# Mixing weights sent four chunks later, and a quarter of their causal zeros set later on GpSimd, in a two-layer decoder trunk

### What is the reference?

```python
def sgu_mixer(h, w_in, v_gain, w_s, b_s, w_out):
    z = jax.nn.gelu(h @ w_in, approximate=False)
    u, v = jnp.split(z, 2, axis=-1)
    v = rms_norm(v, v_gain).reshape(B, nc, CHUNK, SGU_GROUPS, SGU_GROUP_DIM)   # 16 groups of 128
    w_causal = jnp.tril(w_s)                                                   # one 128 x 128 matrix per group
    s = jnp.einsum('gts,bcsgd->bctgd', w_causal, v) + b_s.T[:, :, None]
    return (u * s.reshape(B, S, SGU_WIDTH)) @ w_out
```

### What does the change do?

`MIX_AFTER` moves from chunks 8, 11, 14 and 17 to 12, 15, 18 and 21. The multiplication by `causal` becomes a function over a range of groups: groups 0 to 11 stay where all 16 were, and groups 12 to 15 are cut behind `mix_tail`, ahead of the first gate. `cut_future` does per group exactly what the loop did.

```diff
-MIX_AFTER = (8, 11, 14, 17)
+MIX_AFTER = (12, 15, 18, 21)
...
             pool.wait_ge(causal_cut, 2)
-            for g in range(GROUPS):
-                pool.wait_ge(ws_landed[g // 4], 16)
-                w = mix_w[:, g, 0:WS_COLS]
-                pool.tensor_tensor(w, w, causal[:], ALU.mult).then_inc(mix_cut, 1)
+
+            def cut_future(groups):
+                for g in groups:
+                    pool.wait_ge(ws_landed[g // 4], 16)
+                    w = mix_w[:, g, 0:WS_COLS]
+                    pool.tensor_tensor(w, w, causal[:], ALU.mult).then_inc(mix_cut, 1)
+
+            cut_future(range(GROUPS - 4))
             pool.wait_ge(vmean_ready, 1)
             pool.tensor_tensor(r_v[:, 0:2], v_mean[:, 1, 0:2], half_neg[:, 0:2], ALU.pow).then_inc(rv_ready, 1)
             pool.wait_ge(tail_mean_ready, 1)
             pool.tensor_tensor(r_tail[:], tail_mean[:, 1, :], half_neg[:, 0:TAIL], ALU.pow).then_inc(tail_root, 1)
             mix_tail()
+            cut_future(range(GROUPS - 4, GROUPS))
```

### What did one profiled run look like?

The page is one execution under the profiler, slowest core; times in us unless marked ns, Lnnn a source line. Parts: engine busy times, 40 slices in busy tenths (PEclk is TensorE's granted clock), DMA queues, the critical chain, the costliest instruction groups (busy, mean ns, idle before and its releaser), DMA issues.

```text
span 468.8 us, 7913 instructions; the slowest of 8 cores (465.2 to 468.8 us)
## 1 busy us (share of the span) xinstructions
PE 452.7 (97%) x2820; PEld 382.9 (82%) x2820; DVE 382.9 (82%) x648; ACT 308.2 (66%) x539; POOL 197.0 (42%) x219
## 2 busy tenths in 40 slices
PE   8899999998999999999999989999999999999994
PEld 7889999998999999999999989994754455545662
DVE  2778678897676999999999976588885888889993
ACT  5666568765355788887887645438652978787871
POOL 2255405666133115464564632254200167777630
PEclk9899999999999999999999999999999999999998
DMA  8999997651898887757657595754554899999990
GB/s 211 320 287 335 320 259 230 210 180 48 237 324 302 266 254 229 256 187 221 216 200 231 192 285 183 254 186 145 166 192 141 257 329 326 345 322 319 327 327 24
DMA packets 33498, 112.98 MB, mean 241 GB/s; under 512 B 3561, under 2 KB 6169, under 8 KB 33459
## 3 DMA queue, kind: packets, MB, share of 16 engines
q1 hardware_dynamic: 31104, 110.40, 73.5%
q10 hardware_dynamic: 2227, 2.03, 1.9%
q0 software_dynamic: 128, 0.05, 0.1%
HBM read 111.02 MB, written 1.45 MB: 240 GB/s over the span
## 4 chain that ended last, share of the span: by engine, by line
PE 55%; DVE 27%; issue 7%; DMA 5%; ACT 5%; SPq 0%; POOL 0%; ACTq 0%; DVEq 0%
PE ps L1355 13%; DVE w_l L923 11%; PE ps L1426 6%; PE ps L1356 6%; PE ps L1431 5%; PE ps L1433 5%; PE ps L1432 5%; DVE ff_c L1103 4%; DMA raw_a<-stream 4%; DVE ff_c L1111 3%; ACT w_h L645 3%; PE ps L1450 3%; PE ps L1452 2%; PE ps L1451 2%; DVE ff_a L1120 2%
## 5 line engine op out<-in xcount | busy, mean ns | idle before, releaser
L923 DVE TENSOR_TENSOR w_l<-raw_a,w_h 128x1024 fp32r<-128x1024 f32 x125 | 156.3, 1269 | 20.9 <-ACT w_h L645 20.7
L1355 PE MATMUL ps<-hn_s,w_h 128*128 128x392 f32 x480 | 142.0, 366 | 0.1
L645 ACT ACTIVATE w_h<-raw_a 128x1024 fp32r<-128x1024 f32 x125 | 128.6, 1050 | 10.9 <-DMA raw_a<-stream 8.4
L1356 PE MATMUL ps<-hn_s,w_l 128*128 128x196 f32 x480 | 121.1, 252 | 0.0
L1355 PE MATMUL ps<-act_s,w_h 128*128 128x392 f32 x304 | 89.1, 364 | 3.1 <-issue 1.3
L1356 PEld LDWEIGHTS ps<-hn_s,w_l 128*128 128x128 f32 x480 | 91.7, 191 | 0.0
L1355 PEld LDWEIGHTS ps<-hn_s,w_h 128*128 128x128 f32 x480 | 90.1, 188 | 0.3 <-DVE hn_s L944 0.3
L1356 PE MATMUL ps<-act_s,w_l 128*128 128x196 f32 x304 | 76.7, 252 | 0.0
L923 DVE TENSOR_TENSOR w_l<-raw_b,w_h 128x1024 fp32r<-128x1024 f32 x54 | 66.9, 1268 | 9.0 <-ACT w_h L645 9.0
L1355 PEld LDWEIGHTS ps<-act_s,w_h 128*128 128x128 f32 x304 | 57.1, 188 | 4.0 <-issue 1.4
L1356 PEld LDWEIGHTS ps<-act_s,w_l 128*128 128x128 f32 x304 | 58.1, 191 | 0.0
(11 more groups left out here) (198 smaller groups left out, 784.0 us busy)
## 6 DMA issues: line engine op xcount, KB each, us to landing
raw_a<-stream SPq DMA_DIRECT2D x134, 512.0 KB, 7.0
raw_b<-stream SPq DMA_DIRECT2D x64, 512.0 KB, 6.6
mix_w<-ws_t SPq DMA_DIRECT2D x4, 520.0 KB, 9.4
mix_b<-b_s SPq DMA_DIRECT2D x4, 392.0 KB, 10.2
rel_lines<-line_sb ACTq DMA_DIRECT2D x1, 1138.5 KB, 16.3
raw_a<-stream SPq DMA_DIRECT2D x4, 256.0 KB, 8.3
bias<-rel_lines ACTq DMA_DIRECT2D x1, 845.2 KB
first<-x_first SPq DMA_DIRECT2D x1, 544.0 KB, 3.9
```

What stands on the lines that cost most here:

```text
L645: act.activation(halves(c)[0], raw(c), ACT.Copy).then_inc(hi_split, 1)
L923: dve.tensor_tensor(halves(c)[1], raw(c), halves(c)[0].bitcast(F32), ALU.subtract)\
L1355: pe.matmul(both, stat_h, mov, start=start, stop=False)
L1356: return pe.matmul(both[:, 0], stat_l, mov_h, start=False, stop=stop)
```

### How fast was the old version?

| | us |
|---|---|
| median of 3 runs | 470.06 |
| lowest run | 469.43 |
| profiled execution, its own time | 470.63 |
| its span on the slowest core (core 6) | 468.8 |
| spans of the 8 cores | 465.2 to 468.8 |
| TensorE busy | 452.7 (97%) |
| VectorE busy | 382.9 (82%) |
| ScalarE busy | 308.2 (66%) |
| GpSimd busy | 197.0 (42%) |

### What happened to the run time?

The edit cost 0.83% of the run time.

| | before | after |
|---|---|---|
| median, us | 470.02 (4 runs) | 474.28 (4 runs, 474.00 to 474.39) |
| spans of the 8 cores in the profiled execution, us | 465.2 to 468.8 | 468.6 to 472.3 |
| TensorE busy on the slowest core, us | 452.7 | 454.1 |

The ratio after to before is 1.0083, 95% interval 1.0062 to 1.0104: slower by 3.9 us by the ratio and 4.3 us by the medians, outside the range that was given (468.2 to 471.4 us) and on the other side of the time before. One of the four executions before took 510.26 us, in the slower state of the chip, and the ratio leaves it out.

A forecast was written before the change was run, and what follows sets the result against it. The prediction took TensorE to set the pace from 20 to 124 us. It summed 470.06 - 0.6 (early waits given back) + 0.3 (wait for the seventh mixing product) = 469.8 us, range 468.2 to 471.4 us.

The forecast's parts named there:

- catches up well before the output projection: After the first gate: GpSimd, delayed by 3.8 to 4.7 us of cuts, was to recover before the output projection.
- the late gate at 86 us: After the tail mixing: the moved cuts were to delay the first gate from 82.11 us to near 86 us.
- the 3 us by which ScalarE falls behind: At the first gate: ScalarE's split stands ahead of its next copies, so it was to run some 3 us late.
- the late third addition: VectorE's third mixing addition was to move from 86.78 us to about 90.1 us, done near 90.5 us.
- GpSimd's work of 1.4 us for a group against a turn of 3 us: After the first gate: GpSimd needs about 1.4 us per group, a turn lasts about 3 us, so it catches up.
- TensorE setting the pace in the whole stretch: From 20 to 124 us: TensorE was taken as the limit, with two short waits, 0.25 and 0.58 us.
- one wait of TensorE for the seventh mixing product: Near 89.8 us: TensorE was to wait for the third mixing addition, 0 to 0.7 us, likely 0.3 us.
- a backlog that isn't worked off: ScalarE and VectorE still late at 96 us: TensorE loses some 2.5 us, no early gain, 472.5 us; no separate chance.
- the early gain: Early stretch: one GpSimd cut leaves while VectorE is behind, giving back at most 0.8 us, likely 0.6 us.
- the two marked waits of TensorE: Between 28 and 50 us: TensorE's waits of 0.25 and 0.58 us, the longer for VectorE's `sg_v`, capping the gain.
- Sending the mixing tensors later frees bandwidth that nobody was short of: From 20 to 124 us: transfers near full share, but ScalarE awaits no weight chunk after 24 us; no gain from bandwidth.

### Why was the prediction wrong?

**The main cause.** The change put 3.96 us of cutting on GpSimd directly ahead of the first gate. The first gate came 20.4 us after the start of the `u` stage instead of 16.6 us, VectorE sat idle for 3.0 us in the chain gate, ScalarE's split, ScalarE's copy, and this lag lasted to the end of the stage: the output projection started 49.4 us into it instead of 46.3 us. Behind the longer wait TensorE then ran at half its clock for some microseconds. With only the cuts moved, and the transfers sent as before, the kernel took 474.8 us (ratio 1.0105); with only the sends moved it took 470.2 us (ratio 1.0006); with the same cuts set between GpSimd's two roots instead, 470.7 us.

**The step that failed: that GpSimd, late by 3 to 4 us, "catches up well before the output projection".** The prediction saw the late gate at 86 us relative to the old start, the 3 us by which ScalarE falls behind, and the late third addition; all three are in the trace. It then set GpSimd's work of 1.4 us for a group against a turn of 3 us and took the backlog for gone. It rested on TensorE setting the pace in the whole stretch. But the lag sat in a chain of three engines, VectorE's addition, GpSimd's gate, ScalarE's split and copy and VectorE again, and that chain had no room. From the third to the last but one addition it took 24.5 us before and 24.4 us after, while TensorE needs 23.55 us for the same turns. So a lag of 3.08 us at the third addition was 3.04 us at the last but one. VectorE has the largest part in it: 22.2 us of work in those 24.4 us. In the turns near the end its rows (0.41 or 0.74 us for the mixing addition, 0.34 and 0.36 or 0.61 us for `u`, 1.62 us for the split of a chunk) follow each other without a gap, 2.8 to 2.87 us a turn, against TensorE's turn of 2.77 us with one mixed group and 3.2 us with two. The other 2.2 us are waits for ScalarE, which waited for GpSimd's gate of 1.58 us.

With one VectorE operation of 0.36 to 0.61 us a turn left out, and the first gate as late as ever, those eight turns took 21.0 us on most cores and the projection started 45.8 us into the stage on four of the eight (45.8 to 46.6 us on six), at the full clock. Setting ScalarE's split of the gates behind its copy changed nothing (474.6 us); VectorE then waited for ScalarE's next split instead. So taking that operation off VectorE is shown to be enough. Whether relieving GpSimd or ScalarE would do as well wasn't tried, and the run without the multiplication also let ScalarE start its GELU earlier, so that VectorE alone was the limit isn't shown.

**The price of the lag was mis-sized.** The forecast gave it 0.3 us, as one wait of TensorE for the seventh mixing product. That wait was there (0.62 us on the slowest core, up to 1.30 us). The other and larger wait came at the end of the stage, where TensorE needs the last but one addition before it may start the projection: 3.48 us instead of 1.27 us. That wait of 1.27 us was in the trace before, and TensorE's first product of the projection started 0.2 us behind VectorE's addition there, so every microsecond of lag at that addition is passed on. The forecast didn't look at it. Its own rival, a backlog that isn't worked off, gave 472.5 us; it named the right mechanism, but left out the clock and took the early gain for nothing.

**A second loss, not foreseen.** Behind the idle time of 3.48 us the granted clock was 0.50 (the 1.2 GHz level) until about 118 us, and ten pairs of products took 0.54 us instead of 0.29 us each, 2.5 us on that core. With eight pairs of products put into the wait, the clock stayed at 1.00 on all cores and the kernel took 472.7 us, 1.6 us less than the changed kernel, though the projection started no earlier. That the fall of the clock comes from the idle wait is shown by this.

**The early gain: right in kind, too small.** The forecast was 0.6 us, at most the two marked waits of TensorE (0.25 and 0.58 us). The `u` stage began 2.2 us earlier (medians of the cores, 64.6 and 62.4 us). VectorE reached its first copy into `v_all` 8.5 us after the row of roots on most cores, before it was 10.2 us: 1.7 us. It was 8.5 us on most cores in every kernel with the later sends and 10.1 us or more with only the cuts moved, and in it VectorE's rows beside a cut are the longer ones (0.70 us instead of 0.15 us for the copy into `v_tail`, 1.5 us instead of 1.2 us for a split). The remaining 0.5 us lies before that point and wasn't traced to anything. So the two waits weren't a ceiling; where the rest showed in TensorE's rows wasn't traced. The gain moved the whole `u` stage forward, VectorE's work in it too, and part of it reached the end: with the whole change the projection began at 112.4 us, with the moved cuts alone at 113.9 us (medians of the cores), and the ratios are 1.0083 and 1.0105, some 1.0 us apart. Some of the rest was lost on cores whose first gate came later still (20.6 to 21.1 us into the stage on three of eight).

**"Sending the mixing tensors later frees bandwidth that nobody was short of": half right.** In the early stretch nobody was short. Later somebody was: with only the sends moved, ScalarE waited up to 3.62 us for a chunk near 69 us on some cores, the first gate there came up to 3 us late, and those cores took the clock loss too, so that the slowest core had nothing of the 2.2 us. In that kernel the last cuts, whose transfer came later, also held up GpSimd's root of the values; one late core had only that. With the last cuts set behind that root, between GpSimd's two roots, four cores still had late chunks (1.5 to 4.7 us of waits) and late gates. The fourth transfer of `mix_w` is now sent near 51 us, while the 1,138 KB store of the bias lines on ScalarE's queue (issued near 45 us) is under way; before it was sent at 42.1 us, ahead of that store at 47.7 us. In the kernel with only the sends moved and in the one with the cuts between the roots the store landed after 19 to 21 us on the cores that were spared and after 15.7 to 17.3 us on the others, near the 16 us of before. It isn't so without exception: in the whole change one core had it after 16.1 us and no late chunk. That their meeting is the cause was not tried and stays open.

**The sum.** On the slowest cores: -2.3 us before the `u` stage, +3.0 us in it, +2.75 us behind it, together the 3.5 us between the two profiled spans (468.8 and 472.3 us). By the medians of the cores the three are -2.2, +3.1 and +1.9 us. The forecast had -0.6 and +0.3.

### What carries over to other kernels?

Whether a lag is worked off isn't a question to the engine that starts it but to the whole chain that it passes through. Measure the chain in the trace before: take one kind of row that comes once a turn, here VectorE's mixing addition, and compare the time that several turns of it take (24.5 us) with what TensorE needs for the same turns (23.55 us). If the chain is no faster, a delay of 3 us at the start of a stage is a delay of 3 us at its end, even if every engine in it has some idle time of its own. And look at how the stage ends: a wait of TensorE for that chain that is already there, however short, says that the lag will be paid in full, and here, where it grew from 1.3 to 3.5 us, a stretch at half the clock came on top.

### What did the runs show of the hardware?

TensorE's clock. In the profiled executions of all these kernels the idle time ahead of the output projection and the clock granted in the 10 us behind it go together. After 1.26 to 1.68 us of idle time the clock stayed at 1.00 on all 16 cores that had such a wait. After 1.79 and 1.80 us it stayed at 1.00 on one core and was 0.83 on the other. After 2.05 us or more it was 0.70 to 0.84, on every core; these are means of stretches at 0.50 and at 1.00. So here the loss began well below the 3.5 us of this change, and 1.7 us was free.

VectorE beside GpSimd. The split of a chunk (two inputs of 128x1024) took 1.23 us at 86.43 us, while GpSimd was idle, and 1.63 us at 88.90 us, where GpSimd's `gate_lo` and `gate` ran. In turn a gate that takes 0.61 us took 1.58 us beside the split. The Trainium skill, "SBUF — State Buffer", section "Who interferes with whom", says that a VectorE instruction with two inputs in SBUF contends with a GpSimd instruction that reads SBUF; the trace agrees, with 0.40 us on one side and 0.97 us on the other. This lengthening is part of what fills VectorE's turn of 2.8 us: an estimate from these rows is 2.4 us with 1.23 us for the split. With VectorE's multiplication of `u` left out, five of eight splits took 1.23 to 1.40 us; with it, two of eight.
